# The last feed-forward output, its last four weight rows tile by tile, with turns between products and five stores

### What is the reference?

```python
D_MODEL = 1024; SEQ = 512; D_FF = 2816
def swiglu(h, w_in, w_out):
    gate, up = jnp.split(h @ w_in, 2, axis=-1)
    return (jax.nn.silu(gate) * up) @ w_out

for l in range(DEPTH):
    ...
    x = x + 0.5 * swiglu(rms_norm(x, ffn_norm[l, 1]), ffn_w_in[l, 1], ffn_w_out[l, 1])
return x            # (1, 512, 1024) float32
```

### What was edited?

For the last feed-forward block alone, the last four rows of weights (18 to 21) are multiplied tile by tile: TensorE first waits until all four rows and their hidden tiles are split, then for each of the 8 output tiles it makes the four rows' products, and after the products of tile m it turns tile m - 1. The turns thus leave the end of the program, and the stores are cut into five of 2, 2, 2, 1 and 1 tiles.

```diff
-            for k in range(AHEAD + 3 * SLOTS, FT):
-                rows(k, stop=k == FT - 1)
+            if ph is not plan[-2]:
+                for k in range(AHEAD + 3 * SLOTS, FT):
+                    rows(k, stop=k == FT - 1)
+                return
+
+            for k in range(FT - SLOTS, FT):
+                wait_lo(pe, c1 + k)
+                pe.wait_ge(hid_lo_ready, base + k + 1)
+            for m in range(KT):
+                for k in range(FT - SLOTS, FT):
+                    hi, low = hid_slot(k)
+                    last = products(pe, bank[m][:, :], (c1 + k) % SLOTS, m * P, hi, low, False, k == FT - 1)
+                    if m == KT - 1:
+                        last.then_inc(w_used, 1)
+                if m < KT - 1:
+                    last.then_inc(out_done, 1)
+                if m > 0:
+                    turn_out(pe, plan[-1], m - 1)
+            turn_out(pe, plan[-1], KT - 1)
...
-        STORES = ((0, 4), (4, 6), (6, 8))
-
-        def end_pe(pe, ph):
-            for m in range(KT):
-                pe.wait_ge(x_new, KT * ph["x"] + m + 1)
-                for b in range(TB):
-                    last = pe.transpose(bank[m][:, b * P:(b + 1) * P], x[:, m, b * P:(b + 1) * P], ident[:, :])
-                last.then_inc(y_turned, 1)
+        STORES = ((0, 2), (2, 4), (4, 6), (6, 7), (7, 8))
+
+        def turn_out(pe, ph, m):
+            pe.wait_ge(x_new, KT * ph["x"] + m + 1)
+            for b in range(TB):
+                last = pe.transpose(bank[m][:, b * P:(b + 1) * P], x[:, m, b * P:(b + 1) * P], ident[:, :])
+            last.then_inc(y_turned, 1)
...
-            end_pe(pe, plan[-1])
```

### Where does the old version spend its time?

How to read it: one execution, slowest core, us unless ns; L and a number is a source line. 1 busy time by engine, 2 the same in 40 slices (tenths; PEclk the granted TensorE clock), 3 DMA queues, 4 the chain that set the end, 5 groups by cost and what they waited for, 6 DMA issues and landing times.

```text
span 2471.8 us, 50253 instructions
## 1 busy us (share of the span) xinstructions
PE 2398.6 (97%) x19930; PEld 2075.6 (84%) x19930; DVE 1499.5 (61%) x2329; ACT 1100.8 (45%) x1959; POOL 717.2 (29%) x357
## 2 busy tenths in 40 slices
PE   8999999998989999999999999999999899999998
PEld 6999887777777899988888889998888777799987
DVE  7987456456763798744332157874363576798643
ACT  4555334634553355523343244543353574455522
POOL 4100443332434400143434440004444102400142
PEclk9999999999999999999999999999999999999999
DMA  4333323210001233333344443333232241233331
GB/s 146 98 107 110 100 75 107 77 48 4 5 5 60 87 106 107 102 102 94 113 134 145 145 134 88 102 110 102 96 109 94 72 152 36 85 103 102 114 99 60
DMA packets 248381, 230.81 MB, mean 93 GB/s; under 512 B 17464, under 2 KB 186584, under 8 KB 248216
## 3 DMA queue, kind: packets, MB, share of 16 engines
q1 hardware_dynamic: 248216, 228.47, 29.7%
HBM read 213.73 MB, written 14.68 MB: 92 GB/s over the span
## 4 chain that ended last, share of the span: by engine, by line
PE 85%; DVE 9%; ACT 3%; issue 2%; DMA 0%; SPq 0%; DVEq 0%; ACTq 0%
PE bank L377 10%; PE bank L378 10%; PE bank L379 10%; PE bank L910 9%; PE bank L912 8%; PE bank L911 8%; PE bank L384 6%; PE bank L386 6%; PE bank L385 6%; DVE xa L637 2%; PE bank L1694 1%; ACT probs L2630 1%; DVE xa_lo L667 1%; PE bank L1652 1%; PE bank L1308 1%
## 5 line engine op out<-in xcount | busy, mean ns | idle before, releaser
L352 POOL TENSOR_TENSOR w_lo<-w_raw,w_hi 128x1024 fp32r<-128x1024 f32 x248 | 612.9, 2478 | 1546.5 <-ACT w_hi L347 1539.3
L347 ACT ACTIVATE w_hi<-w_raw 128x1024 fp32r<-128x1024 f32 x248 | 259.5, 1056 | 533.5 <-PE bank L379 373.8
L687 DVE TENSOR_TENSOR hid_hl<-hid,hid_hl 128x512 fp32r<-128x512 f32 x80 | 185.8, 2326 | 213.6 <-ACT hid_hl L681 213.6
L379 PE MATMUL bank<-hid_hl,w_lo 128*128 128x512 f32 x640 | 249.0, 389 | 0.0
L377 PE MATMUL bank<-hid_hl,w_hi 128*128 128x512 f32 x640 | 249.0, 389 | 0.0
L378 PE MATMUL bank<-hid_hl,w_hi 128*128 128x512 f32 x640 | 249.0, 389 | 0.0
L384 PE MATMUL bank<-w_hi,xg_hi 128*128 128x512 f32 x576 | 226.9, 394 | 0.0
L386 PE MATMUL bank<-w_lo,xg_hi 128*128 128x512 f32 x576 | 224.4, 390 | 0.0
L385 PE MATMUL bank<-w_hi,xg_lo 128*128 128x512 f32 x576 | 224.2, 389 | 0.0
L910 PE MATMUL bank<-xa_hi,w_hi 128*128 128x256 f32 x768 | 217.7, 283 | 5.0 <-ACT bank L706 5.0
L911 PE MATMUL bank<-xa_lo,w_hi 128*128 128x256 f32 x768 | 217.3, 283 | 0.0
(11 more groups left out here) (347 smaller groups left out, 5825.2 us busy)
## 6 DMA issues: line engine op xcount, KB each, us to landing
w_raw<-in_ffn_w_in SPq DMA_DIRECT2D x352, 256.0 KB, 3.2
w_raw<-in_ffn_w_out SPq DMA_DIRECT2D x176, 256.0 KB, 2.9
w_raw<-in_w_kv SPq DMA_DIRECT2D x96, 256.0 KB, 3.1
w_raw<-in_rwkv_w_rkv SPq DMA_DIRECT2D x48, 256.0 KB, 2.9
w_raw<-in_attn_w_q SPq DMA_DIRECT2D x48, 256.0 KB, 3.1
k_dram<-stage SPq DMA_DIRECT2D x6, 1024.0 KB, 4.6
v_dram<-stage SPq DMA_DIRECT2D x6, 1024.0 KB, 5.6
keys<-k_dram SPq DMA_DIRECT2D x24, 256.0 KB, 3.5
```

Source lines behind the costliest of these rows:

```text
L347: act.activation(w_hi[:, s, :], w_raw[:, s, :], ACT.Copy).then_inc(w_hi_ready, 1)
L352: pool.tensor_tensor(w_lo[:, s, :], w_raw[:, s, :], w_hi[:, s, :].bitcast(F32), ALU.subtract).then_inc(w_lo_ready, 1)
L379: return pe.matmul(o, lo, x_hi, start=False, stop=stop)
L687: dve.tensor_tensor(low, hid_source(k, i), hi.bitcast(F32), ALU.subtract).then_inc(hid_lo_ready, 1)
```

### What were the times without the change?

| what | us |
|---|---|
| median of 3 runs (2480.05 to 2483.34) | 2482.11 |
| the profiled execution | 2473.52 |
| its span | 2471.8 |
| TensorE busy in the span | 2398.6 (97%) |
| high copies of two neighbouring rows of weights start (last block) | 2434.05 and 2439.49, 5.44 apart |
| last low part of a weight row, GpSimd | starts 2440.63, takes 2.39 |
| last product starts | 2460.75 |
| loads of 256 KB of `ffn_w_out`, issue to landing | 2.9 |

### What happened to the run time?

Change in run time: +0.35%.

The changed kernel took 2489.62 us (median of 15 runs, 2486.27 to 2498.55) against 2482.11 us, the median of 15 runs of the kernel before beside it: the ratio is 1.0035, 95% interval 1.0023 to 1.0047, so about 8.7 us slower (0.0035 x 2482; the two medians lie 7.5 us apart). The profiled execution took 2491.33 us, with a span of 2489.6 us.

A forecast was written before the change was run, and what follows sets the result against it. TensorE was taken to bound the kernel: stall 4.4 us, four rows 21.8 and transposes 2.7 put the products' end at 2468.2, the span's at 2473.4, 1.6 to 2.5 us later than before. Predicted 2484.0 us, range 2480.8 to 2488.0.

The forecast's parts named there:

- 1.6 to 2.5 us: End of the span: forecast at 2473.4 us, this much later than before the change.
- 5.2 us from there to the end of the span: After the last product: update 0.7, transposes 0.5, copy 0.7 us, then about 3 us until the stores end.
- The stall: TensorE before the last block: stands still from 2439.2 to about 2443.65 until all four rows are split, 4.4 us.
- The sum: End of products: 2443.65 + four rows of 5.44 (21.8) + 24 transposes (2.7) = 2468.2 us.
- the slow side: Clock falling in TensorE's new idle stretch too: some 3 us more, 2487.5 us; slower by over 0.2% had chance 0.18.
- Now all but the last 256 KB go out earlier: Stores at the end: only 256 KB remain, 0.9 us by the measured rate, plus some 2 us for start and completion.
- The forecast of about 3 us: Stores at the end: the span was to end about 3 us after the last copy, against 6.2 us before.
- The turns: Transposes on TensorE: none of the 32 removed; 24 ahead of the last product add 2.7 us.

### Why was the prediction wrong?

The change made the kernel about 8.7 us slower (ratio 1.0035, interval 1.0023 to 1.0047), where 1.6 to 2.5 us, 2484.0 us in all and at most 2488.0, were forecast. The loss lies in the last part of the program, from the start of ScalarE's last copy of a weight row's high part to the end of the span: 32.31 us before, 42.08 us after, in one profiled execution each. The main cause of the slower time is that TensorE waits, ahead of its last block, until all four rows are split, and then runs at half clock for a while: with three rows in the block, so that the last one is split while TensorE multiplies, the last part took 34.88 us, 7.2 us less. The other 2.6 us are the turns between the products, which bring nothing back, because ScalarE copies no tile before all eight are updated: with ScalarE's waits for the updated tiles left out, and nothing else, the part took 36.36 us, 5.7 us less.

The forecast missed in two places. It had the products end 2.9 us too early, and it gave 5.2 us from there to the end of the span, where the trace shows 10.5.

- **The stall was forecast rightly.** The last row's slot comes free when row 17 ends, its hidden tile is then split by 2451.55, and TensorE stood still for 4.29 us by the record, or 2451.69 - 2447.01 - 0.23 = 4.45 by the starts of the products around the wait, against 4.4 forecast.
- **The clock behind the stall was the first step that failed.** The sum took the products behind the wait at full speed, 5.44 us a row, and a slower clock only as the slow side, at some 3 us. That price was near; leaving it out of the sum was the error. In the trace the clock is 0.50 from 2451 to 2455, and the first 13 products take 2457.37 - 2451.69 = 5.68 us in place of 13 x 0.227 = 2.95: 2.7 us more. Stall and clock together, 4.4 + 2.7 = 7.1, are what the kernel with three rows in the block gave back (7.2). The trace of the kernel before shows such a fall: in an earlier stage TensorE waits 3.69 us, up to 1940.67, and in the two stretches behind it the clock is a little over half. Timeline, then busy time by stretch, kernel before (us, PE, PEld, DVE, ACT, POOL, PEclk, DMA share, GB/s):

```profile
1940.67 3.43 PE L2199 MATMUL bank<-ident,raw 128*128 128x128 f32 x16 [3.69 <-DVE raw L2326]
```

```profile
1936.00:1938.00 2.00, 0.99 (x10) 0.54 (x6) 1.81 (x3) 1.82 (x3) 0.00 (x0) 1.00 0.75 221
1938.00:1940.00 2.00, 0.00 (x0) 0.00 (x0) 1.41 (x5) 0.40 (x3) 0.00 (x0) 1.00 1.06 302
1940.00:1942.00 2.00, 1.33 (x6) 1.33 (x7) 2.00 (x4) 1.13 (x1) 0.00 (x0) 0.58 0.94 260
1942.00:1944.00 2.00, 2.00 (x12) 1.87 (x10) 2.00 (x12) 1.17 (x5) 0.00 (x0) 0.57 0.02 7
```

  The Trainium skill, "TensorE: Matmul & The Clock Gate", section "Part 1: The HAM clock gate (the "warmup" mystery)", says that the throttled level of the clock is the default, and that activity releases it. The trace of the change agrees, 0.50 behind the wait and 1.00 once the products have run on.
- **"Now all but the last 256 KB go out earlier" failed, and is the largest error.** The forecast followed TensorE and the stores, and left out what stands in ScalarE's queue between its last split and its first copy: eight waits for updated tiles that guard no work in the last phase. After the change the first turn was made at 2459.91 and the first copy at 2480.21, and the end came 5.86 us after the last copy, nearly as before (6.21). With the waits left out, the copies followed the turns and the end came 2.74 us after the last copy: the forecast of about 3 us was right for that, and the 5.2 us from the last product to the end were 5.1. The waits held the copies before the change too, but for little: the eighth tile was updated at 2461.87, the last of the waits (L454) is recorded at 2461.9 and the first copy started at 2462.06, while the first turn, at 0.60 us as in the later runs, was done by about 2461.6 (an estimate). So some 0.5 us of waiting became 20 us. The waits of L454 in the kernel before (count, ns min/median/max, first and last start in us):

```profile
L454 ACTq EVENT_SEMAPHORE  x4: 17/38/38, 13.7 to 2461.9; - x4
```

  The Trainium skill, "TensorE: Matmul & The Clock Gate", section "Architectural detail: the array is 16× 32×32, not 1× 128×128", calls ScalarE's queue strict FIFO; the trace of the change agrees, since copies whose turns were long done stood behind the wait for the eighth tile.
- **The turns cost what was forecast.** They stay on TensorE's path; six sets of four transposes lie between the products (24, where the prediction once says 28) and push the last product back: 24.35 - 21.49 = 2.9 us with three rows in the block, against 2.7 in the sum. With four rows and all turns at the end again the last part was 3.1 us shorter than after the change, 0.3 of it from a shorter stretch of slow clock.
- **Two small sums are off and change nothing.** 2468.2 + 0.7 + 0.5 + 0.7 is 2470.1, not 2470.3, and 2484.0 + 3 is 2487.0, not 2487.5.

The sum as it stands now, for the last part: 4.4 (stall) + 2.7 (clock) + 2.9 (turns) = 10.0, less 0.35 between the last copy and the end (whether the finer stores gave that was not tested alone), against 9.8 measured. With the block at three rows and ScalarE freed, the part took 29.39 us, 2.9 less than before, and the ratio of the times was 0.9988 (0.9972 to 1.0005): the idea of the change holds, but hardly more than the measurement's own uncertainty is to be had from it.

### What carries over to other kernels?

When work is moved forward, follow every engine on its way from one queue entry to the next, also those that the diff does not name: a wait that guarded nothing and cost next to nothing may become the one that holds all the gain (here some 5.4 us). A block that needs its inputs all at once must be no deeper than what the buffers can have ready when it begins: four rows in four slots leave the last split in the open, three hide it. And price a new wait of TensorE with the clock behind it; whether the clock falls can be read behind a wait of like length elsewhere in the same trace. Here 4.3 us of waiting cost 7.

### What did the runs show of the hardware that was not expected?

A single wait of 4.29 us within a stretch of full clock brought the clock to 0.50, and the products started 0.43 us apart in place of 0.23 for the next 5.7 us, or 5.2 us in two other runs with the same wait. The cost, 2.7 or 2.5 us, was more than half of the wait's own. ScalarE's seven copies in a row took 3.53 us, 0.50 us each, though each lasts 0.59 to 0.66 us there and 0.60 us where it waits for its own turn: in a row they overlap.
